# A four-layer RG-LRU and short-convolution trunk on eight cores: the residual addition moved ahead of the recurrence, and fewer gates ahead of a projection

**Trace summary.** The page is one execution under the profiler, slowest core; times in us unless marked ns, Lnnn a source line. Parts: engine busy times, 40 slices in busy tenths (PEclk is TensorE's granted clock), DMA queues, the critical chain, the costliest instruction groups (busy, mean ns, idle before and its releaser), DMA issues.

```text
span 2781.7 us, 41272 instructions; the slowest of 8 cores (2776.2 to 2781.7 us)
## 1 busy us (share of the span) xinstructions
PE 2661.4 (96%) x14057; PEld 1387.1 (50%) x14208; DVE 1683.0 (61%) x1574; ACT 1351.2 (49%) x1562; POOL 1040.0 (37%) x1239
## 2 busy tenths in 40 slices
PE   6999999999999999999999999999999999999995
PEld 2444455555444455556544445555644444555562
DVE  3774277833788248772488625786258852687525
ACT  3662266721666236752366514765137641567312
POOL 2220045510465306541065422563125650365302
PEclk9999999999999999999999999999999999999997
DMA  8836335572456834566246591645716568244513
GB/s 148 133 70 105 60 68 105 102 140 49 79 101 125 165 68 84 116 116 113 42 91 118 105 184 36 119 84 106 125 33 123 100 131 148 54 90 101 112 32 114
DMA packets 129849, 277.85 MB, mean 100 GB/s; under 512 B 61808, under 2 KB 66928, under 8 KB 129136
## 3 DMA queue, kind: packets, MB, share of 16 engines
q0 software_dynamic: 54336, 182.74, 39.9%
q1 hardware_dynamic: 75312, 92.47, 12.4%
HBM read 407.19 MB, written 37.32 MB: 160 GB/s over the span
## 4 chain that ended last, share of the span: by engine, by line
PE 80%; DVE 7%; issue 5%; ACT 4%; POOL 1%; DMA 1%; DVEq 0%; ACTq 0%; POOLq 0%; SPq 0%
PE ps L298 73%; PE ps L324 5%; DVE xc L608 3%; PE ps L311 2%; DVE tx L580 1%; DVE xblk L552 1%; DMA xb_a<-xch 1%; DVE tx L573 1%; ACT xr L413 1%; ACT xc L437 1%; DVE pb L595 1%; ACT xo L389 0%; ACT av L482 0%; ACT L482 0%; ACT ta L484 0%
## 5 line engine op out<-in xcount | busy, mean ns | idle before, releaser
L298 PE MATMUL ps<-xb_b,wring 128*128 128x384 bf16 x6144 | 1019.2, 326 | 1.1 <-DVE ub L630 1.1
L298 PE MATMUL ps<-xb_a,wring 128*128 128x512 bf16 x4009 | 903.7, 381 | 65.9 <-DVE xblk L552 31.5
L298 PEld LDWEIGHTS ps<-xb_b,wring 128*128 128x128 bf16 x6144 | 598.9, 98 | 404.0 <-issue 5.6
L298 PEld LDWEIGHTS ps<-xb_a,wring 128*128 128x128 bf16 x4096 | 399.6, 98 | 554.0 <-issue 82.8
L608 DVE SCALAR_TENSOR_TENSOR xc<-xr,parT,xc 128x1072 f32<-128x1072 bf16 (+1 forms) x192 | 264.2, 1376 | 275.7 <-ACT xc L439 144.4
L740 POOL DMA_DIRECT2D wring<-wall x319 | 183.8, 585 | 492.2 <-PE ps L298 448.6
L298 PE MATMUL ps<-pb,wring 128*128 128x384 bf16 (+1 forms) x1272 | 247.0, 349 | 4.9 <-DVE pb L595 3.7
L298 PE MATMUL ps<-qb,wring 128*128 128x384 bf16 (+1 forms) x1268 | 245.1, 347 | 0.6
L778 POOL TENSOR_SCALAR stat<-stat 128x1 f32<-128x1 f32 x68 | 24.0, 353 | 592.6 <-ACT xo L389 592.6
L324 PE MATMUL ps<-wo,mb 128*128 128x512 bf16 x1044 | 239.5, 382 | 5.9 <-DVE mb L704 3.6
L699 DVE SCALAR_TENSOR_TENSOR cc<-cc,ps 128x1024 f32<-128x1024 f32 (+3 forms) x36 | 41.8, 1162 | 262.6 <-PE ps L298 262.6
(11 more groups left out here) (98 smaller groups left out, 2999.8 us busy)
## 6 DMA issues: line engine op xcount, KB each, us to landing
wring<-wall POOLq DMA_DIRECT2D x319, 512.0 KB, 10.4
xres<-xblk SPq DMA_DIRECT2D x51, 512.0 KB, 3.0
xblk<-xres SPq DMA_DIRECT2D x51, 512.0 KB, 6.6
xblk<-xtok SPq DMA_DIRECT2D x17, 512.0 KB, 6.4
y<-xblk SPq DMA_DIRECT2D x17, 512.0 KB, 2.8
wo<-wout POOLq DMA_DIRECT2D x16, 512.0 KB, 22.3
gbt<-gb SPq DMA_DIRECT2D x4, 1024.0 KB, 38.8
xb_b<-xch POOLq DMA_DIRECT2D x3, 768.0 KB, 21.5
```

The costliest lines, as they stand in the source:

```text
L298: ins = e.matmul(ps[:, n % 8, 0:N], wring[:, un % NSLOT, half, k, :], src[:, k, t * N:(t + 1) * N], start=(k == 0), stop=(k == NCH - 1))
```

**Timings so far.**

| | us |
|---|---|
| median of three runs | 2784.22 |
| lowest, highest | 2782.39, 2784.47 |
| the profiled execution's own time | 2783.49 |
| its span, on the slowest core (core 0) | 2781.7 |
| spans of the eight cores | 2776.2 to 2781.7 |
| TensorE matmuls busy | 2661.4 (96%) |
| VectorE, ScalarE, GpSimd busy | 1683.0, 1351.2, 1040.0 |

**Reference program.**

```
z = x @ w_in + b_in
xr, gr, cb, cc, ch, gc, g_rnn, g_conv = jnp.split(z, SPLITS, axis=-1)
xr_c = conv4(xr) + conv4_b
r, i = sigmoid(blockdiag(xr_c, w_rg_a)), sigmoid(blockdiag(xr_c, w_rg_x))
a = exp(-C_RG * r * softplus(-lam));  b = sqrt(1 - a * a) * i * xr_c
h[t] = a[t] * h[t-1] + b[t]
y_rnn = (h * silu(gr)) @ w_rnn_out
v = conv3(cc * ch)
y_conv = (cb * v * silu(gc)) @ w_conv_out
m = sigmoid(g_rnn) * y_rnn + sigmoid(g_conv) * y_conv
x = LayerNorm(ALPHA * x + m @ w_out)
```

**Modification.** Two lines. In `half_order` the number of gate matmuls placed ahead of `gc` is 2 in every half; it was 2 for two tiles and 4 for three. In `prog_dve` the call of `residual` goes ahead of that of `chain`.

```diff
@@ half_order
         for n in range(0, len(big), step):
             out += big[n:n + step]
-            take = 2 * ((len(T) + 1) // 2) if n == 0 else len(gates)
+            take = 2 if n == 0 else len(gates)
             out += gates[:take]
             gates = gates[take:]
@@ prog_dve
                     ins.then_inc(d_cv, 1)
+                    residual(h, block_at(h, c))
                     if c > 0:
                         chain(h, c - 1)
-                    residual(h, block_at(h, c))
```

**Outcome.** Change in run time: -0.69%.

The changed kernel takes 2764.4 us, median of three runs (2760.9 to 2766.1), a ratio of 0.9931 [0.9917, 0.9945] to the kernel before: 20 us faster; 2767.3 was forecast, with faster at 0.78. The profiled execution took 2764.41 us, with a span of 2762.6 on core 2 (before: 2783.49 and 2781.7 on core 0).

The account below looks back on a forecast made before the run. TensorE's matmuls bound the kernel (2661.4 of 2781.7 us), so only its idle time can be won. Profiled 2783.49 - 14.9 (even) - 2.0 (odd) = 2766.6, with 0.73 added for the median 2767.3; range 2762 to 2773.

Parts of the forecast that it names:

- the even term: Halves 2, 4, 6, chunks 1 to 7: chunk falls from 26.66 to 25.95 us, gaining 0.71 times 21 = 14.9.
- the forecast's lower bound: Even halves: TensorE's own chunk without a wait, 25.04 us.
- the loop: Even halves: `gc` start, convolution's end (E), `pb`, two tanh, back to `gc`'s SiLU; forecast to set the chunk at 25.95 us.
- the odd term: Odd halves: 3.6 us gained over 24 steps, 1.6 lost in four chunks 7, net gain 2.
- The loop bound of 27.84: Odd halves: recurrence loop with residual, whole affine step and two tanh, 27.84 us, just TensorE's own chunk.
- the 9.55 taken as the bound: Odd halves: time from the convolution's end (E) to `pb`, with residual and a whole affine step, 9.55 us.
- The 6.0 that could be won: Odd halves, chunks 0 to 6: upper bound of the gain, 24 steps x 0.25 = 6.0 us.
- The listed sign of this case: Odd halves: waits of the third gate on L630 were listed as showing the forecast wrong.
- the odd halves give it back: Rival: later `pb` makes odd chunks 28.5 us, 24 of them cost 10, total 2779.3; chance 0.14.
- The clean gain: Rival: L798 stays out of the recurrence, even chunks 25.04, gain 34.0 + 5 = 39.0 us, total 2745.2; chance 0.14.
- The slower case: Rival, even halves: both affine steps ahead of `pb`, chunk 28.15 us, 31 lost, total 2813; chance 0.08.
- The chunk of 26.15 that the rule alone gave: Even halves: GpSimd's copy L848 starts first, the multiply waits some 0.2 us; gain 9.9, median 2772.

Follow-up runs that it names:

- Experiment 4: The changed kernel with GpSimd's affine step L798 made to wait until `pb` is written: 2745.9 us, ratio 0.9863.
- experiment 6: The kernel before the change with only GpSimd's affine step made to wait for `pb`: 2778.7 us, ratio 0.9979.
- Experiment 1: The changed kernel with the change kept in the even halves alone, odd halves as in the kernel before: 2760.2 us, ratio 0.9915.

**Why the prediction came out as it did.**

**Right: the place and the mechanism of the even halves.** The wait on L552 went; the statistics ran beside the residual (L787 0.57); L848 and the cast came before the scan or with its start; L798 became ready in the scan and made L590 2.00 long; the wait moved to L641; L800 stayed behind `pb`. Experiment 4 shows that L798 is the cause and not only the last in a row: without it the chunk is the forecast's lower bound, 25.04.

**Mis-sized: the even term, 14.9 forecast, 22.3 measured.** Two things.

- The chunk is 25.73, not 25.95. `pb` came at E + 8.93 where 9.06 was taken, and the SiLU of `gc` starts 0.11 before the tanh ahead of it has ended (806.08 against 805.51 + 0.68), which the loop had not counted. By the loop of the earlier trace rows: SiLU to E 19.19 - 3.71 = 15.48, then 8.93, then 1.42 to the tanh's end, less 0.11: 25.72. A gain of 0.93 a chunk in place of 0.71, a little less in the first ones, makes about 4 us over 21 chunks.
- The other 3.5 us is chunk 7 of h = 4. It was the model for the new chunk, and was itself priced like the other 20, though it held the longest wait of the earlier trace rows, 3.5 us. It was the one chunk already in the new state before, with the residual still behind; experiment 6 puts it at 3.5 us.

**Wrong in sign: the odd term, 2.0 forecast as gain, about 1 lost** (h1, h3 and h5 +0.9). The loop bound of 27.84 held in 17 of the 24 steps. What the working didn't see is that L846 and L573 now meet behind the residual and that the cast goes first in 13 of 24 chunks; with L798 in the recurrence as well, `pb` then came at up to E + 9.84, over the 9.55 taken as the bound. Experiment 4 shows that without L798 the same meeting costs nothing; why two long steps start where the multiply went first is open. The 6.0 that could be won was 5.1, since six steps stood at TensorE's own time before. Over steps 0 to 6 of the four odd halves the gain is 1.9 (168.38, 168.06, 168.14, 168.41 before; 167.64, 167.64, 168.24, 167.59 after) in place of 3.6. In step 6 to 7, 0.4 a half was allowed and 0.6 to 1.2 lost, 3.0 together (25.67, 25.84, 25.83, 26.18 before; 26.85, 26.40, 26.45, 26.80 after). The listed sign of this case, waits of the third gate on L630, is in the profile, but 1.6 us of it; the mechanism of "the odd halves give it back" is real and small. Experiment 1 agrees: without the odd part of the change the kernel is no slower.

**The rivals.** The clean gain did not come; experiment 4 reached the time worked out for it (2745.9 against 2745.2) once L798 was held back. That the even halves gave the 34.0 of that sum is in part chance: the 3.5 of chunk 7 in h = 4 came on top, and the new waits for the last `pb` took it away. The slower case did not come: L798 was ready 1.40 us after the scan's start in the chunk shown.

**The rule weighed.** In the even chunk L848 and L573 both start at 796.89; VectorE's took 1.22 and GpSimd's was held (1.27 for three columns). The Trainium skill, page "SBUF — State Buffer", section "SBUF: two separate sides", has whoever starts first keep the ports: that one of the two is held for the other's length agrees with the pairs of L573 shown above. Which one it is the profile's starts did not tell: in half 3, chunk 1, the cast starts 0.01 earlier and is the one held; in chunk 2 it starts 0.01 earlier and goes first. The chunk of 26.15 that the rule alone gave did not come: the multiply took its 1.22 in all 21 even chunks. (The gain worked out for it is 21 x 0.51 = 10.7, not 9.9; its 2772 stands.)

The profiled execution came within 2.2 us of the 2766.6 that the sum gave for it, and the median within 2.9 of the forecast, because the even term was forecast 7.4 too small and the odd one 3 too good, with 2 us of start and end in between. The way of the whole and the mechanism of the even halves were forecast; that the number is so near is luck.

**What to carry to other kernels.**

When an instruction is moved on one engine, price what the gap lets the other engines start, not only the engine's own queue: here a 1.2 us addition put ahead let GpSimd be early, and that took back about half of the gain. If two engines hold each other up, put the long instruction of the one that isn't urgent behind the urgent chain with an explicit wait; that was worth another 18.5 us here (2764.4 to 2745.9), and in the kernel before only the 3.5 of one chunk. A second edit that only repairs the first (the gates) may be covering a cause that is better taken away itself.

**What the hardware showed that was not expected.**

A one-column GpSimd instruction that takes 0.19 us beside the residual took 2.16 beside the scan, yet the residual, which is as long as the multiply, held nothing. VectorE's residual reads PSUM for one of its two operands; the multiply and the scan read none. That this is why was not tried. And two instructions that start within 0.01 us of each other went in either order, in chunks of the same half with the same program: in the pair of half 3 the chunk where GpSimd won had its `pb` 0.30 us later.
